# Expert 0's rows from one-hot products on TensorE, and an earlier load of expert 2's down weights

### Which function is being tuned?

```python
h = x + m @ w_out                       # m: the gated branches
xn = rms_norm(h, ffn_norm_g)
g_sel = argmax(xn @ w_router_group + b_router_group)
top_v, top_i = top_k(expert logits in group g_sel, 2)
e_w = softmax(top_v) * softmax(group logits)[g_sel]
# per expert e, for the rows that chose it:
hb = silu(xb @ w_exp_gate[e]) * (xb @ w_exp_up[e])
out[rows] += (hb @ w_exp_down[e]) * e_w
y = rms_norm(h + out, final_norm_g)
```

### Which lines change?

Expert 0's rows are no longer gathered. VectorE makes a matrix for each tile of 128 rows (`hot0`): row r, column c holds the row's norm factor where r has place c of expert 0, otherwise zero. TensorE multiplies these with the residual rows on chip, ScalarE copies the sum to `xg[0]`, and the transpose and scaling of expert 0 are done between the token products. GpSimd's first gather is expert 1's. In the weight queue expert 2's down weights stand behind expert 1's gate; two other waits there go, and the second part of expert 3's gate waits for the copied rows. The router's weights lie elsewhere, without zeroed columns (36 columns in place of 128). The routing weights `w1` to `wi_hi` are worked out behind the fourth expert.

```diff
@@ weight queue
             load_gate(1, 1, 1)
+            load_down(2, 2)
             sp.wait_ge(S["h_done"], TILES)
             load_up(1, 1)
             load_down(1, 1)
-            sp.wait_ge(s_xst[0], 48)
-            sp.wait_ge(s_xst[1], 32)
             load_up(2, 2)
-            sp.wait_ge(M[1]["xg_in"], 16)
-            load_down(2, 2)
             sp.wait_ge(S["r_done"], TILES)
             sp.dma_start(flat(wg3[0]), g_v[3, :, 0:4 * DE]).then_inc(S["part_in"], 16)
+            sp.wait_ge(S["x0_in"], 1)
             sp.dma_start(flat(wg3[1]), g_v[3, :, 4 * DE:6 * DE]).then_inc(S["part_in"], 16)
@@ TensorE
-                    last = pe.matmul(bank(2 + i % 2, P, slice(0, r)), xn2T[i % 2][:, k, 0:r], wr[:, k, :], ...)
+                    last = pe.matmul(bank(2 + i % 2, EG + NE, slice(0, r)), xn2T[i % 2][:, k, 0:r], wr[:, k, :], ...)
...
-            keep_busy(7, 2, resid[:, 0, 0:512])
-            pe.wait_ge(S["oh_ready"], 1)
+            keep_busy(7, 1, resid[:, 0, 0:512])
             for i in range(TILES):
+                r = rows_of(i)
+                pe.wait_ge(S["oh_ready"], i + 1)
+                halves = resid[0:r, i, :].rearrange("r (p h t) -> r h p t", h=2, t=KD // 2)
+                for half in range(2):
+                    last = pe.matmul(bank(6, 512, slice(CAP * half, CAP * half + CAP)).rearrange("c (p t) -> c p t", t=KD // 2), hot0[0:r, i, :],
+                                     halves[:, half], start=(i == 0), stop=(i == TILES - 1))
+            last.then_inc(S["tok_done"], 1)
+            pe.wait_ge(S["oh_ready"], TILES + 1)
+            for i in range(TILES):
+                if i == 2:
+                    turn_x(M[0], 0, 0, first=True)
                 for k in range(2):
                     ...
@@ first expert
                 pe.wait_ge(s_wd[j], 16 * use)
+                if first and c == 0:
+                    pe.wait_ge(S["flag_ready"], 1)
                 down(m, s, n, j, swap=last and s == 1)
...
-            keep_busy(7, 5, resid[:, 0, 0:512])
-            turn_x(M[0], 0, 0)
-            pe.wait_ge(S["flag_ready"], 1)
@@ ScalarE
+            act.wait_ge(S["tok_done"], 1)
+            act.copy(xg[0], bank(6)).then_inc(S["x0_in"], 1)
@@ VectorE
+            link(dve.tensor_scalar(pos0, ab[:, :, 0], -4.0 * NT, 4.0 * NT, ALU.mult, ALU.add))
             dve.wait_ge(S["rank_done"], 1)
+            link(dve.tensor_tensor(pos0, pos0, rank[:, :, 0], ALU.add))
+            for i in range(TILES):
+                dve.tensor_scalar(hot0[:, i, :], iota[:, 0:CAP], pos0[:, i:i + 1], rstd2[:, i:i + 1], ALU.is_equal, ALU.mult).then_inc(S["oh_ready"], 1)
...
                 if hot is t32[3]:
-                    dve.wait_ge(S["tok_done"], 1)
+                    dve.wait_ge(s_xst[0], 48)
+                    take_x(M[0], 0, 0)
+                    dve.wait_ge(S["tok_done"], 2)
...
-            take_x(M[0], 0, 0)
-            dve.wait_ge(S["gexp_out"], 2)
...
@@ GpSimd
-            pool.memset(wr, 0.0).then_inc(S["wr_zero"], 1)
...
-            pool.memset(xg[0], 0.0)
             link(pool.memset(xg[1], 0.0))
             pool.wait_ge(S["tok_out"], 1)
-            for e in range(2):
-                gather_x(e, M[e]["xg_in"])
+            gather_x(1, M[1]["xg_in"])
```

More of the change, by code:

```diff
@@ L297, in program @@
         W2D = o
-        wr = at(W2D + 2 * D, KD, P); o += 4 * D
-        assert W2D + 2 * D >= ZB and KD * P == D
+        wr = at(where["causal"][0], KD, EG + NE); o += 4 * D
+        assert where["causal"][0] + KD * (EG + NE) <= where["tri"][0]
         resid = at(o, TILES, D); o += TILES * D
@@ L303, in program @@
         RT = o
-        gmax, least, top1, top2, vdf, vex, gw, s1, s2, w1, w2, w_lo, w_hi, r1, r2, wi_lo, wi_hi = (at(o + j * TILES, TILES) for j in range(17)); o += 17 * TILES
+        gmax, least, top1, top2, vdf, vex, pos0, gw, s1, s2, w1, w2, w_lo, w_hi, r1, r2, wi_lo, wi_hi = (at(o + j * TILES, TILES) for j in range(18)); o += 18 * TILES
         ghot, gsh, gex = (at(o + j * TILES * EG, TILES, EG) for j in range(3)); o += 3 * TILES * EG
@@ L339, in program @@
         onehot = at(o, TILES, 2, CAP)
+        hot0 = at(where["causal"][0] + KD * (EG + NE), TILES, CAP)
+        assert where["causal"][0] + KD * (EG + NE) + TILES * CAP <= where["tri"][0]
         sg = [at(o + s * 256, DE // 2) for s in range(2)]; o += 512
@@ L380, in program @@
         S = {n: sem(n) for n in ("""
-            const_in tab_in const2_in page_in pg_wide gain_in gain_t wqi_in branch_in vnew_in late_in st_ready
+            const_in tab_in const2_in page_in pg_wide gain_in gain_t wqi_in branch_in vnew_in x0_in late_in st_ready
             gi_ready sq_done rt_done dg_ready xt_done xn_ready
-            jp je ki_roped rope_done tp te qs_zero wr_zero
+            jp je ki_roped rope_done tp te qs_zero
             wi_done wl_ready is_done rl_ready acc_done ss_done ss_relu sw_done acc_ev
@@ L525, in _ @@
                 sp.dma_start(rbias[:, EG:], b_router_expert.to_broadcast([P, NE])).then_inc(S["late_in"], 16)
-                sp.wait_ge(S["wr_zero"], 1)
                 sp.dma_start(wr[:, :, 0:EG], w_router_group[0].rearrange("(k p) n -> p k n", p=P)).then_inc(S["late_in"], 16)
@@ L1058, in route @@
                 for k in range(KD):
-                    last = pe.matmul(bank(2 + i % 2, P, slice(0, r)), xn2T[i % 2][:, k, 0:r], wr[:, k, :], start=(k == 0), stop=(k == KD - 1))
+                    last = pe.matmul(bank(2 + i % 2, EG + NE, slice(0, r)), xn2T[i % 2][:, k, 0:r], wr[:, k, :], start=(k == 0), stop=(k == KD - 1))
                 last.then_inc(S["r_done"], 1)
@@ L1077, in _, with turn_x @@
             route(TILES - 1)
+            def turn_x(m, s, n, first=False):
+                if first:
+                    pe.wait_ge(S["x0_in"], 1)
+                else:
+                    pe.wait_ge(m["xg_in"], 16 * (n + s))
+                pe.sem_inc(S["passed"], 1)
+                for t in range(KD // 2):
+                    last = pe.transpose(bank(0, P, at0=t * P), xg[s][:, t:KD // 2 * (P - 1) + t + 1:KD // 2], ident)
+                last.then_inc(m["xt_done"], 1)
             pe.wait_ge(S["tri_ready"], 1)
@@ L1099, in _ @@
             last.then_inc(S["tok_done"], 1)
[L1102 to L1108, removed]
             def gate_up(m, s, n, jg=0, j=0, halves=None, first=False):
@@ L1166, in expert @@
                 pe.wait_ge(s_wd[j], 16 * use)
+                if first and c == 0:
+                    pe.wait_ge(S["flag_ready"], 1)
                 down(m, s, n, j, swap=last and s == 1)
             def turn_last():
-                pe.wait_ge(S["oh_ready"], 2)
+                pe.wait_ge(S["oh_ready"], TILES + 2)
                 for k in range(2):
@@ L1790, in choose, with take_x @@
                 dve.tensor_tensor(row2, hot2, rows, ALU.mult)
+            def take_x(m, s, n):
+                dve.wait_ge(m["xt_done"], n + 1)
+                dve.tensor_tensor(xT[s].rearrange("p t (h c) -> p t h c", h=2), bank(0).rearrange("p (t h c) -> p t h c", h=2, c=CAP),
+                                  g2cols.rearrange("p (h t) -> p t h", t=KD // 2).unsqueeze(3).to_broadcast([P, KD // 2, 2, CAP]),
+                                  ALU.mult).then_inc(m["xt_ev"], 1)
             FIRST_TILES = 2
@@ L1809, in _ @@
             over_e = [P, TILES, NE]
+            rank = bank(4, TILES * NE).rearrange("p (t e) -> p t e", e=NE)
+            link(dve.tensor_scalar(pos0, ab[:, :, 0], -4.0 * NT, 4.0 * NT, ALU.mult, ALU.add))
             dve.wait_ge(S["rank_done"], 1)
-            rank = bank(4, TILES * NE).rearrange("p (t e) -> p t e", e=NE)
+            link(dve.tensor_tensor(pos0, pos0, rank[:, :, 0], ALU.add))
+            for i in range(TILES):
+                dve.tensor_scalar(hot0[:, i, :], iota[:, 0:CAP], pos0[:, i:i + 1], rstd2[:, i:i + 1], ALU.is_equal, ALU.mult).then_inc(S["oh_ready"], 1)
             dve.tensor_tensor(t32[1], rank, t32[3], ALU.mult)
@@ L1820, in _ @@
             ins.then_inc(S["oh_ready"], 1)
-            dve.wait_ge(S["oh_ready"], 1)
+            dve.wait_ge(S["oh_ready"], TILES + 1)
             for hot, r, sl in ((t32[3], r1, s1), (t32[4], r2, s2)):
@@ L1915, in _ @@
                     expert(M[s], s, i, 16 * i if i else None)
+            dve.wait_ge(S["gexp_out"], 2)
+            link(dve.tensor_reduce(gw, gex, AX, ALU.add))
+            link(dve.tensor_scalar(gmax, vex, 1.0, None, ALU.add))
+            link(dve.tensor_tensor(gw, gw, gmax, ALU.mult))
+            link(dve.reciprocal(w1, gw))
+            link(dve.tensor_tensor(w2, w1, vex, ALU.mult))
+            link(dve.tensor_tensor(top1, s1, s2, ALU.is_lt))
+            link(dve.tensor_scalar(top2, top1, -1.0, 1.0, ALU.mult, ALU.add))
+            for w, first, second in ((w_lo, top1, top2), (w_hi, top2, top1)):
+                link(dve.tensor_tensor(gw, w1, first, ALU.mult))
+                link(dve.tensor_tensor(gmax, w2, second, ALU.mult))
+                link(dve.tensor_tensor(w, gw, gmax, ALU.add))
```

(6 more changed lines are left out.)

### What does the profiler show before the change?

The page is one execution under the profiler, slowest core; times in us unless marked ns, Lnnn a source line. Parts: engine busy times, 40 slices in busy tenths (PEclk is TensorE's granted clock), DMA queues, the critical chain, the costliest instruction groups (busy, mean ns, idle before and its releaser), DMA issues.

```text
span 1046.1 us, 13877 instructions
## 1 busy us (share of the span) xinstructions
PE 943.4 (90%) x5531; PEld 596.3 (57%) x5531; DVE 383.4 (37%) x845; ACT 176.6 (17%) x402; POOL 213.1 (20%) x307
## 2 busy tenths in 40 slices
PE   7989999999999999999998998997887887887885
PEld 6744444777777767764553665654554554554551
DVE  3169999977543322321173121111101101101117
ACT  3143111313343324001030000000000000000003
POOL 2740641062111210000002121121111111111112
PEclk9999999999999999999999999999999999999999
DMA  9930212222207647931059999999999999999996
GB/s 343 387 128 1 75 36 98 87 80 82 81 1 229 252 165 187 392 113 62 27 233 362 420 421 422 425 422 420 426 425 420 423 424 422 427 423 422 421 398 232
DMA packets 53821, 282.82 MB, mean 270 GB/s; under 512 B 8815, under 2 KB 9683, under 8 KB 33159
## 3 DMA queue, kind: packets, MB, share of 16 engines
q1 hardware_dynamic: 43095, 245.72, 58.6%
q0 software_dynamic: 10624, 36.44, 9.6%
q10 hardware_dynamic: 56, 0.01, 0.0%
HBM read 266.89 MB, written 22.65 MB: 277 GB/s over the span
## 4 chain that ended last, share of the span: by engine, by line
PE 55%; DMA 27%; DVE 3%; issue 1%; ACT 1%; SPq 1%; POOL 0%; POOLq 0%; ACTq 0%; DVEq 0%
DMA arena<-in_w_exp_up 26%; PE psum L842 6%; PE psum L1017 6%; PE psum L864 5%; PE psum L679 5%; PE psum L1035 5%; PE psum L1128 5%; PE psum L1129 5%; PE psum L1146 3%; PE psum L957 1%; PE psum L1120 1%; PE psum L910 1%; PE psum L936 1%; PE psum L1059 1%; PE psum L995 1%
## 5 line engine op out<-in xcount | busy, mean ns | idle before, releaser
L1128 PE MATMUL psum<-arena 128*64 128x256 f32 x960 | 164.2, 399 | 39.2 <-DMA arena<-in_w_exp_up 39.2
L1129 PE MATMUL psum<-arena 128*64 128x256 f32 x960 | 162.3, 394 | 0.0
L1146 PE MATMUL psum<-arena 128*64 128x512 f32 x512 | 116.9, 597 | 17.7 <-ACT arena L1456 17.7
L1128 PEld LDWEIGHTS psum<-arena 128*64 128x64 f32 x960 | 79.7, 141 | 88.2 <-DMA arena<-in_w_exp_up 46.6
L1877 DVE TENSOR_TENSOR arena<-arena,psum 128x256 f32<-128x256 f32 x32 | 13.5, 421 | 266.4 <-ACT arena L1452 266.4
L1129 PEld LDWEIGHTS psum<-arena 128*64 128x64 f32 x960 | 94.5, 143 | 15.8 <-issue 1.3
L679 PE MATMUL psum<-arena 128*128 128x512 f32 x192 | 84.5, 594 | 0.2 <-ACT arena L1329 0.2
L1146 PEld LDWEIGHTS psum<-arena 128*64 128x64 f32 x512 | 40.4, 136 | 72.1 <-issue 72.1
L1452 ACT ACTIVATE arena<-psum 128x256 f32<-128x256 f32 x32 | 12.3, 384 | 406.9 <-PE psum L1129 378.7
L2156 POOL CAST arena<-arena 128x1 int32 x30 | 5.6, 185 | 315.5 <-DVE arena L1887 315.5
L1887 DVE COPY arena<-psum 128x512 f32<-128x512 f32 x30 | 20.8, 692 | 129.2 <-PE psum L1146 129.2
(11 more groups left out here) (326 smaller groups left out, 1166.3 us busy)
## 6 DMA issues: line engine op xcount, KB each, us to landing
arena<-in_w_exp_down SPq DMA_DIRECT2D x32, 2048.0 KB, 36.8
arena<-in_w_exp_gate SPq DMA_DIRECT2D x28, 2048.0 KB, 32.5
arena<-in_w_exp_up SPq DMA_DIRECT2D x19, 2048.0 KB, 36.9
arena<-in_w_exp_up SPq DMA_DIRECT2D x26, 1024.0 KB, 31.3
arena<-in_w_in SPq DMA_DIRECT2D x7, 2048.0 KB, 9.3
y_d<-arena SPq DMA_DIRECT2D x1, 8192.0 KB
arena<-in_w_exp_gate SPq DMA_DIRECT2D x7, 1024.0 KB, 15.8
arena<-in_x_prompt SPq DMA_DIRECT2D x8, 512.0 KB, 6.3
```

The source lines that it names most:

```text
L1128: pe.matmul(bank(2 + s, 256, rows), x_k, gate, start=(k == 0), stop=(k == KD - 1), skip_group_check=True)
L1129: last = pe.matmul(bank(2 + s, 256, rows, 256), x_k, up, start=False, stop=(k == KD - 1), skip_group_check=True)
L1146: last = pe.matmul(bank(4 + s, 512, slice(at_row, at_row + 64)), hT[s][:, k % 2, CAP * (k // 2):CAP * (k // 2) + CAP], wd[j][:, k, 512 * h ...
```

### How long did it take before?

| | before |
|---|---|
| median of 3 runs | 1048.49 us (1047.87 to 1048.66) |
| the profiled execution | 1047.77 us, span 1046.1 us |
| PE busy | 943.4 us (90%) |
| DVE busy | 383.4 us (37%) |
| DMA moved | 282.82 MB, mean 270 GB/s |
| chain that ended last | PE 55%, DMA 27% (`in_w_exp_up` 26%) |

### What did the forecast say?

Bounds: the serial chain to expert 0's rows, then the weight queue at 421 GB/s. Freed weights 8.7 us less 1.9 us for later indices, about 6.8, taken as 6.5, tail unchanged: predicted 1042.0 us, between 1039.8 and 1044.8.

### Did it help?

New time over old: 0.9947, so faster.

| | before | after |
|---|---|---|
| median | 1048.18 us (4 runs, 1047.56 to 1048.66) | 1042.26 us (4 runs, 1040.66 to 1043.26) |
| ratio | | 0.9947, 95% interval 0.9933 to 0.9961 |
| span of the profiled run | 1046.1 us | 1040.6 us |
| DMA moved | 282.82 MB | 282.66 MB |

The changed kernel is faster by 5.9 us. The time is 0.3 us from the forecast one, but several terms of the forecast's sum are far off.

A forecast was written before the change was run, and what follows sets the result against it.

The forecast's parts named there:

- That the weight queue sets the end: Behind expert 0's start the weight queue is the limit, at 421 GB/s; the end follows when it is full and bytes left.
- 8.7 us for 3.67 MB that no longer wait: Weight queue: expert 2's down weights and 1536 KB of expert 3's gate stop waiting for the gather, worth 8.7 us at 421 GB/s.
- Ten one-hot products in 2.2 us: Chain to expert 0's rows: ten products of 64 columns by 512 take about 2.2 us, by 3.58 us for sixteen.
- Expert 0 4.9 us earlier, the token indices 1.9 us later: Expert 0 starts near 551.9, not 556.75; the indices slip about 1.9 us, as VectorE takes expert 0's rows first.
- The sum: 8.7 us less 1.9 us for the later indices, 6.8 us, taken as 6.5: Weight queue's net gain: 8.7 us less 1.9 us, about 6.8 us; taken as 6.5 for little slack in freed buffers.
- That the earlier flag and the weighting hold TensorE up and the queue runs dry twice: Strongest counter-case: early flag and VectorE's moved weighting delay TensorE before the first experts release buffers; 1049.5 us, no separate chance.

### Why was the prediction right, and where its terms were not?

The main cause, outright: in the kernel before, 3.67 MB of weights (expert 2's down, three quarters of expert 3's gate) were issued only when a gather had landed, from 555.34 us on, and the loads that follow, issued from 560.50 us on, stood behind them. In the changed kernel these weights go out without that wait (the last 512 KB of them at 552.80 us), and the following loads, issued from 560.38 us on, meet a nearly empty queue. The 2 MB of down weights carry most of it: with them moved alone, and the gather kept, the kernel took 1043.08 us against 1047.94 before; with the one-hot rows alone and the down weights behind the gather, 1051.66 us. The full change took 1042.26 us.

- **That the weight queue sets the end: right.** From 575 to 700 us it moved 421 GB/s before and 422 after, and the time followed the moment when the queue could go on: with the next loads issued 1.58 us earlier than in the changed kernel the median was 1.7 us lower (1040.57 us), with them 5.7 us later it was 5.9 us higher (1048.20 us). The bytes moved by 576 us, added up over windows of 2 us, go the same way: 1.78 MB more than before in the changed kernel, 1.65 MB more with the down weights moved alone, 0.12 MB less in the kernel of 1048.20 us, and 2.21 MB less in the one of 1051.66 us.
- **8.7 us for 3.67 MB that no longer wait: right in kind, and shown for the larger part.** The 2 MB of down weights moved alone gave 4.9 us, where their bytes at 421 GB/s make 5.0. No run moves the 1.57 MB of gate weights by themselves. Where the 2 MB go instead matters little: issued behind the up weights, some 70 us later than in the changed kernel, the kernel took 1043.59 us.
- **Ten one-hot products in 2.2 us: wrong, the mis-sized term.** They took 4.62 us. Sixteen records in 3.58 us were read as sixteen products; they are eight, since each fp32 product appears as two records. The right reading gives 3.58 / 8 x 10 = 4.5 us. The page "FP8 and Floating Point Precision" of the Trainium skill, section "TensorE Precision Notes", gives four passes through the array for a true fp32 product. If a pass takes one cycle a column, which no run tests, the trace agrees: seven filler products (they only keep TensorE busy) of 512 columns, 128 wide, took 6.10 us at a granted clock of 1.00 (2.4 GHz), 0.87 us each or 4.1 cycles a column. The one-hot products, 64 wide, took 0.46 us each.
- **Expert 0 4.9 us earlier, the token indices 1.9 us later: both wrong, mostly for that reason.** Expert 0 started 2.16 us earlier (554.59 against 556.75). The indices came 4.66 us later: VectorE's own steps ahead of them ended 1.7 us later, and then it waited 2.29 us for rows that TensorE was still multiplying, a wait that the forecast did not have. The last part of expert 3's gate, which waits for the flag behind them, was issued at 559.93.
- **The sum: 8.7 us less 1.9 us for the later indices, 6.8 us, taken as 6.5.** The loads that waited for the gather before went out at 555.34, the one that waits for the flag now at 559.93. With this delay of 4.59 us the same sum gives 8.7 - 4.6 = 4.1 us. The run gained 5.9. Of the difference the missing gather's traffic is 0.4 us (0.16 MB), and some 1.2 us lie in the last loads: 0.49 MB that came ahead of the last up weights before came behind them. Why that order changed stays open. So it is partly luck that the forecast of 1042.0 us came within 0.3 us: the delay was taken 2.7 us too short, and two gains that it did not have made up for some 1.6 us of this.
- **That the earlier flag and the weighting hold TensorE up and the queue runs dry twice: did not happen.** Expert 0's gate and up took 7.10 us, as before, and from 575 to 700 us the queue moved 422 GB/s.

What the one-hot rows are good for is not their own speed. With the new load order but a gathered expert 0, and no load waiting for the gather, the kernel took 1048.20 us, as before: the gather ran beside the weights and took 6.37 us in place of 4.07, TensorE was busy for only 0.76 of 3 us, its granted clock then fell to 0.50 (1.2 GHz), and gate and up took 9.55 us. The page "DMA: Bandwidth & Descriptors" of the Trainium skill, section "Issuing engines are not separate DMA queues", says that DMAs of all issuing engines run on the same 16 engines and interleave. The traces agree: the gather took 3.56 us beside an emptying queue and 6.37 us beside one at 400 GB/s. So a gather had to be kept away from the weights by a wait, or done without. The first costs little (1043.08 us), the second about the same; whether the one-hot rows gain the 0.8 us between them is within the spread.

### What carries over to other kernels?

Where a full load queue sets the end, look for the point at which it last runs empty, and ask which issue lets it go on and how many bytes stand ahead of that issue. Loads that wait there for something they don't need are worth their bytes over the queue's rate (4.9 us measured for 2 MB, 5.0 by the rate), less what that issue itself slips. A small gather that is waited for should meet an emptying queue or be replaced. And before a product is priced by a row of the trace, count how many records one product leaves.

### What was not expected of the hardware?

- With router products of 36 columns the granted clock went to 0.50 as the last of them ran or just behind them, in all six kernels that have them. In the two with 128 columns it stayed at 1.00, and one of these is the changed kernel in all else. The seven filler products behind took 7.14 to 8.69 us in the six and 6.10 us in the two.
- A gather of 128 rows of 2 KB took 3.56 and 4.07 us beside an emptying weight queue (174 and 201 GB/s from 551 to 558 us), and 6.37 and 7.05 us beside one at about 400 GB/s.
